# Reordering the opening of attention in an eight-core hybrid encoder: q transposes 2 and 3, key tiles 14 and 15

### What does this kernel compute?

```python
def attention_mixer(h, w_in, w_out, q_gain, k_gain, cos, sin):
    proj = h @ w_in                       # (B, S, 1536): q 1024 | k 256 | v 256
    q, k, v = split(proj)                 # heads of 128
    q = apply_rope(rms_norm(q, q_gain), cos, sin) * (128 ** -0.5)
    k = apply_rope(rms_norm(k, k_gain), cos, sin)
    def one_block(q_blk):
        s = einsum('bkgqd,bksd->bkgqs', q_blk, k)
        p = softmax(s, axis=-1)
        return einsum('bkgqs,bksd->bkgqd', p, v)
    return o @ w_out
```

### What does the change do?

The number of spare matmuls ahead of the first scores falls from 24 to 16. Key tile 15 moves in the list of units behind the two halves of q tile 4, and step 5 gets 16 spare matmuls before its scores. SyncE's list for tile 14 of the MLP issues the transposes of q tiles 2 and 3, each with the table load behind it, ahead of u tile 14's transpose. By the lists, key tile 14 is then made in step 0, the halves of q tile 4 in steps 1 and 2, key tile 15 in step 3, the first half of q tile 5 in step 4, its second half and the first half of q tile 6 in step 5.

```diff
--- before.py
+++ after.py
@@ -26,12 +26,12 @@
 Q_LAG = {4: 3, 5: 4}
 
 
-K_AHEAD = 3
+K_AHEAD = 2
 
 
 def spare_before(n):
 
-    return {4: 8}.get(n, 0)
+    return {4: 8, 5: 16}.get(n, 0)
 
 
 def spare_after(n):
@@ -49,8 +49,9 @@
 
 def spare_units():
 
-    k = [("k", c, 0) for c in (12, 13, 14, 15)]
+    k = [("k", c, 0) for c in (12, 13, 14)]
     q = [("q", c, hf) for c in range(Q_FIRST, 16) for hf in range(2)]
+    q[2:2] = [("k", 15, 0)]
     o = [("o", c, hf) for c in range(12) for hf in range(2)]
     return k + q + o
 
@@ -1745,11 +1746,11 @@
                         elif c == 14:
                             transpose_q(s, 2)
                             table_q(s, 4)
+                            transpose_q(s, 3)
+                            table_q(s, 5)
                             transpose_u(s, 1, c)
                             table_k(s, 12)
                             transpose_k(s, 10)
-                            transpose_q(s, 3)
-                            table_q(s, 5)
                         else:
                             transpose_u(s, 1, c)
                             if c >= 4 and c % 2 == 0:
```

### Where does the old version spend its time?

One profiled execution on the slowest core, in us unless ns is written; L12 is line 12 of the kernel. 1 busy time (PEld: TensorE's weight loads), 2 busy tenths in 40 slices (PEclk: granted clock), 3 DMA queues, 4 the chain that ended last, 5 costly groups with the idle time before them and its releaser, 6 DMA issues.

```text
span 3853.2 us, 59650 instructions; the slowest of 8 cores (3837.2 to 3853.2 us)
## 1 busy us (share of the span) xinstructions
PE 3720.3 (97%) x20480; PEld 1817.4 (47%) x20480; DVE 1598.9 (41%) x2374; ACT 1617.3 (42%) x2827; POOL 1014.9 (26%) x918
## 2 busy tenths in 40 slices
PE   6999988999999999999999999999999999999999
PEld 3444443444445665444444444444444466644444
DVE  5565543233363334222355665432222633342224
ACT  4654442223247885111335544421112488831113
POOL 2454442222133200111224544311122431021111
PEclk9999999999999999999999999999999999999999
DMA  9322269534345222412562212693123443123212
GB/s 186 61 39 44 39 105 208 88 77 92 67 91 95 50 42 50 66 27 40 78 154 54 43 35 44 132 160 59 23 44 55 87 79 55 34 36 60 44 22 88
DMA packets 411426, 275.13 MB, mean 71 GB/s; under 512 B 273792, under 2 KB 370304, under 8 KB 410624
## 3 DMA queue, kind: packets, MB, share of 16 engines
q0 software_dynamic: 96032, 111.16, 19.3%
q1 hardware_dynamic: 315104, 160.17, 18.4%
HBM read 275.46 MB, written 41.94 MB: 82 GB/s over the span
## 4 chain that ended last, share of the span: by engine, by line
PE 88%; DMA 3%; ACT 2%; issue 2%; DVE 2%; SPq 1%; POOL 1%; ACTq 0%; DVEq 0%; POOLq 0%
PE psall L330 82%; PE psall L329 5%; ACT sb_M L1002 1%; DMA at_scr<-sb_M 1%; SPq L1616 1%; DMA sb_ring<-ret_w_in 1%; DMA sb_uT<-sb_U 1%; POOL sb_M L1499 1%; DVE sb_M L1103 1%; DVE sb_M L1093 0%; DMA sb_M<-yg_scr 0%; DVE sb_M L1092 0%; PE psall L396 0%; DVE sb_U L1051 0%; ACT sb_M L805 0%
## 5 line engine op out<-in xcount | busy, mean ns | idle before, releaser
L330 PE MATMUL psall<-sb_ring,sb_M 128*128 128x512 bf16 x5120 | 1117.6, 380 | 27.1 <-DMA sb_M<-yg_scr 27.1
L330 PE MATMUL psall<-sb_uT,sb_ring 128*128 128x512 bf16 x5120 | 1118.9, 379 | 9.0 <-ACT sb_M L776 7.3
L330 PE MATMUL psall<-sb_ring,sb_uT 128*128 128x512 bf16 x3328 | 819.4, 381 | 12.3 <-DMA sb_uT<-sb_U 8.7
L330 PEld LDWEIGHTS psall<-sb_ring,sb_M 128*128 128x128 bf16 x5120 | 501.4, 98 | 637.4 <-issue 38.6
L330 PEld LDWEIGHTS psall<-sb_uT,sb_ring 128*128 128x128 bf16 x5120 | 499.0, 98 | 609.8 <-issue 14.5
L906 ACT ACTIVATE sb_M<-psall 128x512 f32<-128x512 f32 x512 | 305.0, 597 | 1118.0 <-PE psall L330 1109.3
L1185 DVE TENSOR_TENSOR sb_M<-sb_M,psall 128x1024 f32<-128x1024 f32 x288 | 351.4, 1220 | 670.5 <-PE psall L330 664.8
L1002 ACT ACTIVATE sb_M<-psall 128x1024 bf16<-128x1024 f32 x512 | 512.5, 1023 | 61.7 <-PE psall L330 43.2
L1485 POOL TENSOR_TENSOR sb_M<-sb_M 128x512 bf16<-128x512 f32 x256 | 267.1, 1043 | 1003.4 <-ACT sb_M L906 1003.4
L330 PEld LDWEIGHTS psall<-sb_ring,sb_uT 128*128 128x128 bf16 x3328 | 325.4, 98 | 408.0 <-issue 24.9
L1200 DVE TENSOR_TENSOR sb_M<-sb_M 128x512 bf16<-128x512 f32 x256 | 180.1, 704 | 646.1 <-ACT sb_M L906 646.0
(11 more groups left out here) (93 smaller groups left out, 2237.5 us busy)
## 6 DMA issues: line engine op xcount, KB each, us to landing
sb_ring<-mlp_w POOLq DMA_DIRECT2D x64, 1024.0 KB, 13.5
sb_M<-x SPq DMA_DIRECT2D x64, 512.0 KB, 5.4
sb_ring<-ret_w_in POOLq DMA_DIRECT2D x16, 1024.0 KB, 12.9
yg_scr<-sb_M SPq DMA_DIRECT2D x128, 128.0 KB, 1.8
y<-sb_M SPq DMA_DIRECT2D x32, 512.0 KB, 4.2
sb_ring<-ret_w_in POOLq DMA_DIRECT2D x16, 512.0 KB, 13.8
sb_ring<-ret_w_out POOLq DMA_DIRECT2D x8, 1024.0 KB, 9.4
sb_ring<-attn_w_in POOLq DMA_DIRECT2D x6, 1024.0 KB, 11.9
```

The lines of the kernel that those rows point to most:

```text
L330: return e.matmul(out, w, x, start=start, stop=stop)
```

### What were the times without the change?

| | before |
|---|---|
| median of 3 runs | 3854.34 us (3851.01 to 4185.40) |
| profiled execution, its own time | 3855.32 us |
| span of its slowest core (core 3) | 3853.2 us |
| spans of the 8 cores | 3837.2 to 3853.2 us |
| mean granted TensorE clock of the cores | 0.995 to 0.996 |
| TensorE busy | 3720.3 us, 97% of the span |
| VectorE, ScalarE, GpSimd busy | 41%, 42%, 26% |
| chain of waits, share of TensorE | 88% |

### Did it help?

The edit hardly moved the run time (+0.37%).

The kernel after the change is slower by 0.37%: the ratio to the kernel before is 1.0037, with a 95% interval of 1.0019 to 1.0055, some 14 us. The executions of after took 3866.32 and 3868.37 us (profiled: 3868.37 us, span 3866.5 us on core 5); those of before lay between 3848.24 and 3862.76 us.

A forecast was written before the change was run, and what follows sets the result against it. The prediction took TensorE (97% busy) to bound the kernel, with the change acting only at attention's two openings per core. Gain and give-back, 2 x (-2.3 + 2.6), came to about +1 us: 3855 us, between 3847 and 3862.

The forecast's parts named there:

- The wait of the first scores for q tile 3's transpose goes: Opening of attention: q tile 3's transpose goes out earlier and lands near 1159.2, so a wait of 4.3 us vanishes.
- some 2.3 us: Opening of attention: the first exponential moves from 1166.82 to about 1164.4, a gain of some 2.3 us per sequence.
- removes no matmul: Opening of attention, step 0: moving key tile 14 there removes no matmul; no cost or gain was given for it.
- The thread from the late key tile 15 over GpSimd: Step 5: q tile 6 waits for q tile 5's products, behind GpSimd's late keys; stall of 2 to 3 us per sequence.
- 2 x (-2.3 + 2.6): Both sequences of a core: gain of 2.3 us against give-back of 2.6 us each, about +1 us in all.
- The slower end that was named: Opening steps: late keys 14, 15 and q tile 5 delay further exponentials, 4 us per sequence, 3863 us; no separate chance.
- The last few steps also lose their filler, under 1 us: Last few steps of attention: they lose their filler matmuls, a cost of under 1 us.

### Why was the prediction wrong?

It forecast 3855 us and no measurable change; the kernel became 0.37% slower, 3866 to 3868 us, above the range of 3847 to 3862.

The lengths below are read at the two openings of attention, where each core starts on a sequence's 256 softmax steps. Those of whole stretches are medians over 16 openings (8 cores, 2 sequences), counted from the eviction of the last key pair that is made ahead of attention, and by the exponentials, one per step; single waits and instructions are those of the slowest core in the first opening. A unit is 8 spare matmuls that make one key tile or half a q tile.

The main cause, as the runs show it: the change puts key tile 15 three steps later and an extra projection unit (the first half of q tile 6) ahead of step 5's scores, and together these cost 6.3 of the 7.3 us that each opening of attention loses. With both put back the attention took 337.05 us from the last key pair's eviction to the last exponential, against 343.36 after and 336.05 before. Either one alone keeps most of the loss: with the unit alone taken away it took 341.60 us, and the scores of step 7 then waited 3.5 us for the late keys; with key tile 15 alone put back it took 344.08 us, and the early unit's products blocked VectorE's normalisation of the first head, for which TensorE waited 2.95 us. There are two or three gates one behind the other, and opening one only brings the next.

Point by point:

- The wait of the first scores for q tile 3's transpose goes: right in the main. It fell from 4.3 to 1.6 us, and what is left is not the limit, as the second scores then waited 4.2 us for the products of key tiles 12 and 13. SyncE's new order alone made the kernel faster, 0.9988 (0.9978 to 0.9998), or 1.75 us per opening.
- The first exponential comes "some 2.3 us" earlier per sequence: measured 1.1. The forecast took the time of the key products (VectorE's multiplication by the rotary tables) from the trace of before and left out that their table load moves back in SyncE's list. Counted from the transpose ahead of all the moved ones (MLP input tile 13), it was issued at 6.6 instead of 4.6 us (1158.91 - 1152.31 against 1157.39 - 1152.76), landed after 3.59 us and held VectorE by 1.35 us; with the load put right behind q tile 2's transpose, the exponential came 1.3 us earlier, 2.4 us ahead of the kernel before, as forecast.
- Moving key tile 14 into step 0 "removes no matmul": true, but the term was put at nothing, and where the matmuls stand has a price. Ahead of the first scores the tile ran next to a wait and cost almost nothing: with SyncE's new order alone the first exponential came after 12.7 us, and with the tile in step 0 after 12.4. Inside the steps its 8 matmuls are 8 more to do, since every unit comes one step later and one more stands in step 5. With key tile 15 and the extra unit put back, and this and SyncE's order left, the openings were 1.0 us longer than before and 2.75 us longer than with SyncE's order alone.
- The thread from the late key tile 15 over GpSimd to VectorE's products of q tile 5 and the PSUM bank that q tile 6 wants: seen rightly, and TensorE did wait for it. GpSimd was idle for 13.25 us and then took keys 14 and 15 before q tile 4. The stall was 3.65 us, where 2 to 3 had been worked out. With GpSimd's rotation of q tile 4 ahead of the keys the wait was 0.4 us and the opening 2.9 us shorter.
- The step that failed is the second term of the sum, "2 x (-2.3 + 2.6)": 2.6 us for the late keys, the stall and the lost filler, where the stretch from the first to the eighth exponential grew by 9.0 us. From the seventh to the eighth exponential the kernel after takes 8.7 us, 1182.15 to 1190.86, where before it took 0.9: 0.9 us to the end of q tile 5's second half, 3.65 us of waiting, 3.16 us for the first half of q tile 6, 1.0 us for the scores and the step to ScalarE. The forecast priced only the waiting and put the time of the extra unit at nothing. The rest of the 9.0 us lies ahead of the seventh exponential. That one starts 1.3 us behind its scores (0.7 us before), as ScalarE now has the statistics of the late keys to do as well ahead of it, and the unit of step 0 took 3.20 us where the one before took 2.68. With the measured terms the sum is 2 x (-1.1 + 9.0 - 0.6), or 14.6 us; the 0.6 us came back in the rest of the attention, with 8 matmuls fewer to do.
- The slower clock behind the stall was left out, too. Granted clock and busy time in windows of 5 us, kernel after, and of 1 us inside the unit (start:end us, length, PE busy (count), the same for PEld, DVE, ACT and POOL, then PEclk, DMA share, GB/s):

```profile
1180.00:1185.00 5.00, 3.05 (x21) 1.44 (x18) 0.51 (x1) 2.96 (x7) 4.80 (x5) 1.00 0.06 13
1185.00:1190.00 5.00, 3.30 (x9) 1.29 (x10) 3.61 (x5) 0.00 (x0) 4.10 (x4) 0.69 0.52 146
1190.00:1195.00 5.00, 5.00 (x46) 3.08 (x45) 2.28 (x6) 4.60 (x7) 0.82 (x2) 0.97 0.01 3
1188.00:1189.00 1.00, 1.00 (x3) 0.30 (x2) 0.87 (x1) 0.00 (x0) 1.00 (x1) 0.50 0.64 234
1189.00:1190.00 1.00, 1.00 (x4) 0.44 (x3) 0.00 (x0) 0.00 (x0) 1.00 (x2) 0.50 0.02 8
```

  From 1185 to 1190 us, around the end of the 3.65 us without a matmul, the granted clock is 0.69 of 2.4 GHz on average, a mix of its two levels (1.2 and 2.4 GHz); inside the unit, from 1188 to 1190 us, it is 0.50, also where the DMA queues are nearly idle (share 0.02). The 8 matmuls of the unit took 3.37 us instead of 1.89: 1.5 us more per opening. The Trainium skill, "TensorE: Matmul & The Clock Gate", Part 1, says that an idle array is gated to 1.2 GHz and that activity releases it again; this trace agrees, 3.37 / 8 = 0.42 us for one 128x512 matmul against 1.89 / 8 = 0.24 us.
- The slower end that was named, late keys and late q tile 5 holding up further exponentials, has the direction and part of the mechanism. The keys' own wait showed only once the unit's stall was gone (3.5 us with the unit taken away, 1.8 us with GpSimd's order changed), and this rival left out the unit's own time as well. Its 4 us per sequence give 2 x (4 - 2.3), or 3.4 us, and so 3858 us; its 3863 needs 4 us left over after the gain. The measured time is 3 to 5 us above even that.
- "The last few steps also lose their filler, under 1 us": no loss shows, as the steps behind the eighth exponential were 0.6 us shorter, but it wasn't tried alone. Why 8 matmuls fewer there, 1.9 us at the full clock, save only 0.6 us stays open.

### What carries over to other kernels?

When work that fills a wait is moved, ask first whether it was free where it stood: here a unit in front of a wait cost almost nothing, and a unit behind one cost its whole time, at half the clock since TensorE had just been idle for 3.65 us. When a tile is made later, follow it through every engine that works in program order to the last reader, and look at what stands behind it in each of those programs, because that is what waits (here GpSimd kept q tile 4 behind keys that had not come). And when two parts of a change feed the same chain, undo them one at a time and together: here taking the extra unit away gave 1.8 us per opening, putting the key tile back -0.7 us, and both together 6.3 us.

### What did the runs show of the hardware?

Three sizes are of use. One transpose of 128x1024 took SyncE 1.22 us to issue and landed 3.05 us after its issue, so the place in SyncE's list is worth more than a microsecond for each transpose ahead. The load of a key table took 3.59 us to land in the kernel after, with transposes on both sides of it in SyncE's list. And after 3.65 us without matmuls the next unit ran at the lower clock. So did most of what followed 3.5 us of waiting in the kernel with the extra unit taken away: the first two scores matmuls still took 0.59 us, the 8 value matmuls behind them 1.00 us against 0.62 us at the full clock, and the granted clock from 1184 to 1186 us was 0.58.
